# Residual additions of two tiles in one operation, with the low parts two tiles behind

## The edit

One residual operation covers two tiles, and `h_ready` counts pairs. The low part of a tile is made at four positions behind its scaling instead of two. The split of weight unit 2 in the first half goes from position 6 to 8; that of unit 3 in the second half stays at position 3.

```diff
         def act_h_step(act, e, n, h, k):
             if e:
-                act.wait_ge(S("h_ready"), 16 * (e - 1) + 8 * h + k + 1)
+                act.wait_ge(S("h_ready"), 8 * (e - 1) + 4 * h + k // 2 + 1)
...
         def dve_residual(dve, e, h, k):
-            dve.wait_ge(S("fn_ready"), 16 * (e - 1) + 8 * h + k + 1)
-            dve.tensor_tensor(hT[:, k, half(h)], hT[:, k, half(h)], f_v[:, k, half(h)], ALU.add)\
+            dve.wait_ge(S("fn_ready"), 16 * (e - 1) + 8 * h + k + 2)
+            dve.tensor_tensor(hT[:, k:k + 2, half(h)], hT[:, k:k + 2, half(h)], f_v[:, k:k + 2, half(h)], ALU.add)\
                 .then_inc(S("h_ready"), 1)
...
         def dve_entry(dve, e, post, pre, u0):
-            splits = {(0, 6): 2, (1, 3): 3}
+            splits = {(0, 8): 2, (1, 3): 3}
...
             for h in range(2):
                 if e:
                     dve_recip(dve, e, "froot", h)
-                for i in range(KC + 2):
+                for i in range(KC + 4):
                     if e and i < KC:
                         dve_post(dve, e, post, h, i)
-                    if e and 1 <= i < KC + 1:
-                        dve_residual(dve, e, h, i - 1)
-                    if i >= 2 and pre is not None:
-                        dve_h_low(dve, e, pre, h, i - 2)
+                    if e and i % 2 == 0 and 2 <= i < KC + 2:
+                        dve_residual(dve, e, h, i - 2)
+                    if i >= 4 and pre is not None:
+                        dve_h_low(dve, e, pre, h, i - 4)
                     if pre is not None and (h, i) in splits:
                         dve_unit(dve, u0 + splits[h, i])
...
         def pe_last(pe):
-                pe.wait_ge(S("h_ready"), 16 * (ENDS - 1) + (KC if i < 2 else 2 * KC))
+                pe.wait_ge(S("h_ready"), 8 * (ENDS - 1) + (4 if i < 2 else 8))
```

## The computation

```python
def rms_norm(x, g):
    xf = x.astype(jnp.float32)
    y = xf * lax.rsqrt(jnp.mean(xf * xf, axis=-1, keepdims=True) + RMS_EPS)
    return (y * g.astype(jnp.float32)).astype(x.dtype)

def swiglu(x, wg, wu, wd):
    return (jax.nn.silu(x @ wg) * (x @ wu)) @ wd
...
    for l in range(DEPTH):
        p = {n: a[l] for n, a in W.items()}
        nr = p['norms']
        h = h + 0.5 * rms_norm(swiglu(rms_norm(h, nr[0]), p['ffn_gate'][0], p['ffn_up'][0], p['ffn_down'][0]), nr[1])
        m, st = token_mix(rms_norm(h, nr[2]), pos0, None if past_fn is None else past_fn(l), p)
        h = h + rms_norm(m, nr[3])
        h = h + 0.5 * rms_norm(swiglu(rms_norm(h, nr[4]), p['ffn_gate'][1], p['ffn_up'][1], p['ffn_down'][1]), nr[5])
```

## The kernel as it stood

| what | value |
|---|---|
| median time of 3 runs | 2600.44 us (2597.75 to 2601.44) |
| time of the profiled execution | 2599.79 us |
| its span | 2598.0 us |
| TensorE matmul, busy | 2460.7 us (95%) |
| VectorE, busy | 1380.5 us (53%) |
| ScalarE, busy | 877.4 us (34%) |
| mean granted TensorE clock | 0.979 |
| chain that ended last | PE 84%, DVE 11%, ACT 3% |

### Profiler output for the unedited kernel

How to read it: one execution, slowest core, us unless ns; L and a number is a source line. 1 busy time by engine, 2 the same in 40 slices (tenths; PEclk the granted TensorE clock), 3 DMA queues, 4 the chain that set the end, 5 groups by cost and what they waited for, 6 DMA issues and landing times.

```text
span 2598.0 us, 54335 instructions
## 1 busy us (share of the span) xinstructions
PE 2460.7 (95%) x23419; PEld 2335.8 (90%) x23419; DVE 1380.5 (53%) x2017; ACT 877.4 (34%) x1530; POOL 28.5 (1%) x34
## 2 busy tenths in 40 slices
PE   7999999998878899999999999999988889999998
PEld 6999999996568899999989999999756788999998
DVE  3444326876776664442264442279676866544423
ACT  4222224225631342222242222241466224322222
POOL 0000000010000000000000000000100000000000
PEclk9999999997999999999999999999979999999998
DMA  3333333513020223333323333343301111333332
GB/s 111 89 89 90 91 91 98 119 50 98 1 67 16 87 66 93 93 89 90 90 80 92 89 90 89 97 122 90 92 24 38 43 34 55 98 96 89 89 94 70
DMA packets 406502, 206.97 MB, mean 80 GB/s; under 512 B 51732, under 2 KB 403774, under 8 KB 406256
## 3 DMA queue, kind: packets, MB, share of 16 engines
q1 hardware_dynamic: 406336, 204.55, 27.7%
HBM read 197.86 MB, written 11.30 MB: 81 GB/s over the span
## 4 chain that ended last, share of the span: by engine, by line
PE 84%; DVE 11%; ACT 3%; issue 1%; DMA 0%; DVEq 0%; SPq 0%; ACTq 0%
PE ps L555 21%; PE ps L558 21%; PE ps L556 21%; PE ps L329 2%; PE ps L330 2%; PE ps L331 2%; PE ps L292 2%; PE ps L365 1%; PE ps L1416 1%; PE ps L1432 1%; PE ps L1471 1%; DVE wks L1542 1%; PE ps L2104 1%; PE ps L1452 1%; PE ps L2151 1%
## 5 line engine op out<-in xcount | busy, mean ns | idle before, releaser
L555 PE MATMUL ps<-xnH,wH 128*128 128x260 f32 x3232 | 845.7, 283 | 8.3 <-DVE wL L543 4.9
L556 PE MATMUL ps<-xnL,wH 128*128 128x260 f32 x3232 | 840.9, 282 | 0.0
L558 PE MATMUL ps<-xnH,wL 128*128 128x260 f32 x3232 | 650.5, 283 | 0.0
L555 PEld LDWEIGHTS ps<-xnH,wH 128*128 128x128 f32 x3232 | 609.7, 189 | 11.7 <-ACT rstd L409 5.9
L556 PEld LDWEIGHTS ps<-xnL,wH 128*128 128x128 f32 x3232 | 607.7, 188 | 0.2
L543 DVE TENSOR_TENSOR wL<-nat,wH 128x1024 fp32r<-128x1024 f32 (+1 forms) x336 | 390.0, 1182 | 397.6 <-ACT wH L539 396.5
L558 PEld LDWEIGHTS ps<-xnH,wL 128*128 128x128 f32 x3232 | 497.7, 188 | 0.0
L539 ACT ACTIVATE wH<-nat 128x1024 fp32r<-128x1024 f32 (+1 forms) x336 | 343.2, 1024 | 422.7 <-DMA nat<-in_ffn_down 193.9
L556 PE MATMUL ps<-actL,wH 128*128 128x260 f32 x1296 | 338.8, 283 | 0.0
L555 PE MATMUL ps<-actH,wH 128*128 128x260 f32 x1296 | 338.8, 283 | 0.0
L558 PE MATMUL ps<-actH,wL 128*128 128x260 f32 x1296 | 261.1, 283 | 0.0
(11 more groups left out here) (378 smaller groups left out, 3285.7 us busy)
## 6 DMA issues: line engine op xcount, KB each, us to landing
nat<-in_ffn_gate SPq DMA_DIRECT2D x88, 512.0 KB, 3.6
nat<-in_ffn_up SPq DMA_DIRECT2D x88, 512.0 KB, 3.6
nat<-in_ffn_down SPq DMA_DIRECT2D x64, 512.0 KB, 4.0
nat<-in_w_in SPq DMA_DIRECT2D x36, 512.0 KB, 3.7
nat<-in_ffn_down SPq DMA_DIRECT2D x32, 384.0 KB, 3.4
nat<-in_w_out SPq DMA_DIRECT2D x48, 128.0 KB, 2.7
big<-in_cmp_w SPq DMA_DIRECT2D x16, 256.0 KB, 5.5
nat<-in_w_in SPq DMA_DIRECT2D x16, 256.0 KB, 3.1
```

Source lines behind the costliest of these rows:

```text
L555: pe.matmul(out, wH[:, slot(u), k, :], x[:, t], start=first and k == 0, stop=False)
L556: pe.matmul(out, wH[:, slot(u), k, :], xl[:, k0 + k, t], start=False, stop=False)
L558: ins = pe.matmul(ps[:, bank + h, 0:HALF], wL[:, slot(u), k, :], x[:, half(h)], start=False, stop=last and k == nk - 1)
```

## Forecast, written ahead of the run

TensorE was taken as the limit, set by when each half's first low parts arrive. About 2.2 us lost at five starts, 11 us, less small gains such as 0.5 us at the ending, gave 2611 us, range 2604 to 2618.

## Measured

Change in run time: +0.66%.

The changed kernel takes 2616.4 us (median of 5 runs, 2612.06 to 2618.3), against 2599.97 us before, measured beside it. The ratio is 1.0066, with a 95% interval of 1.0052 to 1.008: slower by 17 us, between 13.5 and 21.

The account below looks back on a forecast made before the run.

Parts of the forecast that it names:

- 2.2 us per start and 11 us: Second half's beginning: the split ahead of low part 0 waits for ScalarE, so TensorE loses about 2.2 us, 11 for five.
- ScalarE's time: Second half's split: ScalarE's high half taken to start at 434.94 and last 1.05 us, so VectorE waits until about 435.9.
- The paired residual as such: Residuals on VectorE: a pair takes about 0.71 us against two of 0.42, partly overlapped at issue; a small gain.
- the half a microsecond expected back from the last residuals: Ending path: the final residuals, now paired, give back about 0.5 us.
- The step that was short: All five starts behind a sublayer: the four unread ones taken as like the mixer's in the first layer, 11 us lost.
- the 0.5 that were taken from the other kind of start: First half's head: low part 0 comes 0.5 us later, read at one start and taken for all five.
- The relief: First half, ahead of low part 5: it comes about 0.2 us earlier, and the 1.55 us wait mostly remains.
- The rival: First half's 1.55 us wait disappears at five starts, second half stays hidden: about 2592 us; chance of faster 0.06.

## Review

### Why the prediction was right, and where its sum was short

**The cause.** The kernel is slower because, in the second half of a sublayer's start, the split of a weight unit (VectorE's subtraction that leaves the unit's low part, once ScalarE has made the high part) now stands ahead of the activations' first low part in VectorE's order. VectorE takes the two in that order, and the split waits for ScalarE, 1.44 us in the trace; so low part 0 comes late, and TensorE, which had been fed without a gap, stands idle 2.26 us at each of five starts (all but the first, which has no sublayer behind it, and the last, which has none ahead): 11.3 us. With the split alone moved back behind the first two low parts the wait was gone and the kernel took 2604.5 us, 1.0028 of before in place of 1.0066. With the split alone moved ahead of the first low part in the old kernel, with no paired residual at all, a wait of 1.93 us appeared at the same five places and the kernel took 2615.14 us, 1.0071 of before. The prediction said 2.2 us per start and 11 us; that was right, step by step: at the mixer's start of layer one, issue of the second half's low part 0 was put near 438.0 and came at 437.59, in a trace that was half a microsecond ahead (TensorE ended its work ahead of this start at 421.32 and not 421.78).

One part of the agreement is luck. The prediction took ScalarE's time from the old trace as it stood. But the pair holds ScalarE back: behind VectorE's reciprocal the first residual begins 0.40 us later and lasts 0.27 longer, 0.67 us together. It came out even because VectorE also left the first half earlier: that reciprocal began at 429.89 and not 431.14, 0.79 us earlier when the lead of the trace is taken off.

**The paired residual as such.** It was put at about 0.71 us against two of 0.42, and measured 0.693 against two of 0.421. It saves 0.15 us by the durations, but in a row of operations the next one is issued 0.61 us later, against 2 x 0.34: 0.07 us saved. The Trainium skill, in "VectorE: DVE Perf Modes", section "The TRN2 errata — SBUF-src ops pay a fixed extra latency per instruction", says that one large tile pays the exposed memory latency once and many small tiles pay it each time; this trace agrees for single durations (0.15 us less) and shows that half of it was overlapped already (0.07). What the pair costs is larger: it holds ScalarE's first high part back until two tiles are added. With single residuals and everything else as changed the wait was 1.32 us and the kernel took 2609.98 us, so 0.94 us of each 2.26 come from the pair: 0.67 by way of the split that waits behind it, and 0.27 from the second pair, which stands between the split and low part 0. Of the half a microsecond expected back from the last residuals, 0.3 came: the last transposes waited 7.1 us for them in place of 7.4.

**The step that was short.** The prediction took the other four starts to be like the one it read, and summed to about 10.5 us; measured were 17 (13.5 to 21). Two terms were missing at the two starts behind the mixer. At the other starts the first low part of the first half had waited 0.70 us for ScalarE before, which hid part of the later order; behind the mixer it had not waited, so the later order shows in full: TensorE waits 4.28 us in place of 2.94, 1.34 us more and not the 0.5 that were taken from the other kind of start (0.55 measured there). And the new wait ahead of the second half was followed there by a stretch at half clock: mean granted clock 0.56 in the next 3.9 us. With 18 idle products in the wait, in one run, the clock stayed at 1.00 and the two starts were shorter by 3.3 us together. With these, waits (11.9 us) and half clock (3.3 us) make 15.2 us, which lies in the interval.

A third difference stands in the two traces, and whether the change brings it is open. The first half of the layer-one start behind the mixer ran its beginning at half clock in the changed kernel and not before; at the layer-two start both did. From the first product to the sixth tile the two starts took 9.07 and 8.97 us, against 6.86 at the others; before they took 7.60 and 10.38, against 7.60. That is 1.5 us more in all. With the old order put back in these two first halves (and the split behind the low parts) the half clock was there just the same, so the longer wait isn't its cause.

**The relief.** The wait of 1.55 us ahead of the sixth tile of the first half became 0.81, so it gave back 0.74 us per start, where the prediction had it mostly remain. The later head ate 0.55 us of that at three starts, and 1.34, so more than all of it, at two. A net gain of 0.2 us per start was forecast and it was 0.19 at three starts, and a loss of 0.6 at the others. With the first half alone as changed, and the second put back, the kernel was at 1.0008 of before (0.9999 to 1.0017), so the first half matters little either way. The rival was that this wait disappears while the second half stays hidden behind TensorE's third weight unit, a gain of 8 us. Both of its conditions failed: half of the wait stayed, and the second half wasn't hidden any more. The first failure alone was enough: with the first half alone as changed the second stayed hidden, and nothing was won.

**What stays open.** With the split behind the low parts the ratio was 1.0028, while the trace has only 0.5 us of waits more than before. The two profiled executions differ by 3.9 us (2601.9 and 2598.0), and of that about 3.5 is found: the 0.5 us of waits, 1.4 us from tile 2 of the second halves, which came 0.29 us later at five starts, and 1.6 us from the half clock at the beginnings behind the mixer, at both starts now and at one before. Most of the remainder goes with a lower mean granted clock in those runs (0.976 to 0.978, against 0.978 to 0.985 before); the one run at 0.978 was 1.0 us above the kernel before at that clock. Whether that order brings the lower clock or those runs drew it isn't settled.

### What to carry to other kernels

When an operation is put at a fixed position in an engine's order, ask anew what stands ahead of what whenever a lag or a grouping beside it changes: here a constant that was left alone turned from "behind low part 1" to "ahead of low part 0", and cost more than the change could have won. Find for each stage the one operation that the limiting engine waits for first, and let nothing that waits for a third engine stand before it. A start read in one place isn't all starts: check each kind for what holds its first operation up.

### What was not expected of the hardware

A wait of 2.26 us was followed by half clock at two of five starts, and not at the three others, where the same wait stands. A wait of 1.93 us in the old kernel, with only its split moved ahead, was followed by half clock at two of five, one of them another start: in that profiled execution the granted clock was 0.55 from 438.2 to 442.0, but 1.00 from 927.0 to 931.0. With the wait filled by products, or at 1.32 us, none followed. Ahead of the first half behind the mixer, a wait of 2.94 us was followed by half clock at one of the two starts in the kernel before, and at both with only these two first halves in the old order. So idle times of the same length were followed by the lower level at one start and not at another; what decides it isn't shown. The Trainium skill, in "TensorE: Matmul & The Clock Gate", section "What's actually happening", says that the throttled state is the default and activity releases it; the filled wait agrees, with a clock of 1.00 behind it at both starts behind the mixer.

Much of the kernel's own spread goes with the clock: over 21 runs of the kernel before, the mean granted clock lay between 0.977 and 0.983 and the time between 2602.72 and 2595.99 us, with the highest clock on the shortest run. At 0.979 alone it still lay between 2598.87 and 2602.72. A change worth 2 us is below that spread, and even among runs of like clock it takes several of them.
